# GpSimd's low half of u held for the third pair of one-hots, and selection lookups that read PSUM

**Trace summary.** The page is one execution under the profiler, slowest core; times in us unless marked ns, Lnnn a source line. Parts: engine busy times, 40 slices in busy tenths (PEclk is TensorE's granted clock), DMA queues, the critical chain, the costliest instruction groups (busy, mean ns, idle before and its releaser), DMA issues. The chain is left out here.

```text
span 2221.8 us, 29477 instructions
## 1 busy us (share of the span) xinstructions
PE 1951.5 (88%) x11347; PEld 1777.6 (80%) x11347; DVE 1521.3 (68%) x2531; ACT 882.8 (40%) x1749; POOL 790.2 (36%) x430
## 2 busy tenths in 40 slices
PE   4999589687889889899999988888729999999998
PEld 3999589487887679799999988888727888777776
DVE  3676645621413111698999989999637899888886
ACT  2355211123322022324443368888313344334333
POOL 0333041033430032376877755444521222222220
PEclk8999789688999899999999999999869999999999
DMA  4231100024634122368998978888989999999994
GB/s 130 59 84 42 46 1 1 34 85 123 204 119 152 48 72 76 103 248 294 347 372 302 348 244 313 327 310 324 382 326 365 401 397 400 399 399 397 399 401 162
DMA packets 211498, 512.97 MB, mean 231 GB/s; under 512 B 13216, under 2 KB 143008, under 8 KB 174496
## 3 DMA queue, kind: packets, MB, share of 16 engines
q1 hardware_dynamic: 172768, 259.43, 34.7%
q0 software_dynamic: 27648, 201.34, 23.1%
q10 hardware_dynamic: 10944, 50.34, 5.6%
HBM read 451.26 MB, written 59.80 MB: 230 GB/s over the span
## 5 line engine op out<-in xcount | busy, mean ns | idle before, releaser
L1737 POOL TENSOR_TENSOR ex_ulo<-ex_u,ex_uhi 128x1024 fp32r<-128x1024 f32 x128 | 331.4, 2594 | 275.0 <-ACT ex_uhi L1763 272.8
L1849 PE MATMUL ps<-xhi,ex_uhi 128*128 128x384 f32 x1024 | 357.4, 349 | 37.6 <-ACT ex_h L1792 25.9
L1849 PE MATMUL ps<-xlo,ex_uhi 128*128 128x384 f32 x1024 | 347.8, 340 | 0.0
L1849 PE MATMUL ps<-xhi,ex_ulo 128*128 128x384 f32 x1024 | 347.6, 339 | 0.0
L1476 POOL DMA_INDIRECT ga_ring<-in_uv,ga_idx x138 | 173.0, 1254 | 313.2 <-DVE po_acc_s L1502 170.7
L2149 PE MATMUL ps<-po_vhi,po_whi 128*128 128x512 f32 x768 | 239.1, 392 | 48.7 <-DVE po_wlo L2183 48.3
L2116 ACT CAST po_vhi<-po_v 128x1024 fp32r<-128x1024 f32 x128 | 133.7, 1046 | 324.3 <-DMA po_v<-in_peer_v 295.0
L2149 PE MATMUL ps<-po_vlo,po_whi 128*128 128x512 f32 x768 | 237.6, 391 | 0.0
L2149 PE MATMUL ps<-po_vhi,po_wlo 128*128 128x512 f32 x768 | 237.0, 390 | 0.0
L1849 PEld LDWEIGHTS ps<-xhi,ex_uhi 128*128 128x128 f32 x1024 | 197.0, 192 | 41.0 <-issue 28.2
L2149 PEld LDWEIGHTS ps<-po_vhi,po_whi 128*128 128x128 f32 x768 | 143.2, 188 | 84.3 <-issue 55.7
(11 more groups left out here) (396 smaller groups left out, 4209.4 us busy)
## 6 DMA issues: line engine op xcount, KB each, us to landing
ex_u<-in_uT SPq DMA_DIRECT2D x128, 512.0 KB, 5.7
po_v<-in_peer_v SPq DMA_DIRECT2D x64, 1024.0 KB, 10.7
acts<-ex_h ACTq DMA_DIRECT2D x64, 384.0 KB, 6.8
gates<-scores ACTq DMA_DIRECT2D x12, 2048.0 KB, 11.8
po_w<-acts SPq DMA_DIRECT2D x32, 768.0 KB, 12.6
po_g<-gates SPq DMA_DIRECT2D x32, 768.0 KB, 15.8
in_w_raw<-in_w_in SPq DMA_DIRECT2D x24, 512.0 KB, 4.1
at_cache<-in_cacheT SPq DMA_DIRECT2D x6, 1024.0 KB, 6.2
```

The costliest lines, as they stand in the source:

```text
L1737: pool.tensor_tensor(ulo[:, j % 3], u[:, j % 3], uhi[:, j % 3].bitcast(F32), ALU.subtract).then_inc(low, 1)
L1849: mm = pe.matmul(ps[:, j % 2, 0:ND], w[:, j % 3, k, :], x[:, k, :], start=(k == 0 and n == 0), stop=(k == KT - 1 and n == 2))
```

**Old kernel.**

| what | us |
|---|---|
| time, median of 3 (lowest to highest) | 2215.05 (2205.59 to 2224.82) |
| the profiled execution: its time, its span | 2223.56, 2221.8 |
| whole span: TensorE, VectorE, ScalarE, GpSimd busy | 1951.5, 1521.3, 882.8, 790.2 |
| 1060 to 1200 (selections, 140 us): TensorE, VectorE, ScalarE, GpSimd busy | 134.61, 138.25, 56.34, 108.57 |
| 1400 to 1480 (spread steps, 80 us): the same | 69.73, 80.00, 66.33, 40.28 |
| 1640 to 2200 (output, 560 us): the same | 522.84, 471.53, 216.56, 123.31 |
| L1948, 128x2048, 8 times | 28.7 (mean 3.590 each) |
| L1946, 128x2048, 8 times | 21.9 (mean 2.740 each) |
| L1502 into ps, one of two sources in PSUM, 128x1024, 92 times | 118.0 (mean 1.283 each) |
| L1737, GpSimd's low half, 128 times | 331.4 (mean 2.594, lowest 2.352) |

**Computes.**

```python
s = jnp.einsum('thpd,hpkd->thpk', q, keys).astype(F32)
sv, si = lax.top_k(s, PEER_TOPK)                       # 16 best of 128, in both lists
cand = sv[:, :, 0, :, None] + sv[:, :, 1, None, :]
cv, ci = lax.top_k(cand.reshape(N, PEER_HEADS, PEER_TOPK * PEER_TOPK), PEER_TOPK)
i1 = jnp.take_along_axis(si[:, :, 0], ci // PEER_TOPK, axis=-1)   # the lookups
i2 = jnp.take_along_axis(si[:, :, 1], ci % PEER_TOPK, axis=-1)
eidx = (i1 * PEER_NKEYS + i2).reshape(N, PEER_HEADS * PEER_TOPK)
gate = jax.nn.softmax(cv, axis=-1).reshape(N, PEER_HEADS * PEER_TOPK)
...
h = jax.nn.gelu(jnp.einsum('tkd,td->tk', u_tab[ib], xb).astype(F32))
return jnp.einsum('tk,tkd->td', (gb * h).astype(xb.dtype), v_tab[ib])
```

**Patch.** Two things. In the spread steps, GpSimd waits, before it makes the low half of `u[j+2]`, until VectorE has made all three pairs of one-hots of step `j`. And the two small tables that the lookups compare and multiply with, the list of digits and the list of positions, lie in PSUM banks 2 and 3 and no longer in SBUF; both banks are otherwise unused before the spread steps.

```diff
-        wheref = sb("wheref", [P, PH, 2, TOPK])
+        wheref = ps[:, 3, 0:PH * 2 * TOPK].rearrange("p (h q a) -> p h q a", q=2, a=TOPK)
+        digits = ps[:, 2, 0:TOPK + 1]
...
             for j in range(NKEY + 1):
+                if 0 <= j - FIRST_SPREAD < QUADS // PER_STEP:
+
+                    pool.wait_ge(hots, PER_STEP * (j - FIRST_SPREAD + 1))
                 if j + 2 < NKEY:
                     rest(j + 2)
...
             dve.memset(idle[:, :], 0.0)
+            dve.tensor_copy(digits, cst[:, C_IOTA:C_IOTA + TOPK + 1])
...
                     after(dve.tensor_tensor(eq, last(p2[:, q].bitcast(F32).unsqueeze(2), TOPK),
-                                            over(cst[:, C_IOTA + 1 - q:C_IOTA + 1 - q + TOPK], 1, nj), ALU.is_equal))
+                                            over(digits[:, 1 - q:1 - q + TOPK], 1, nj), ALU.is_equal))
                     after(dve.tensor_tensor(e4, e4, over(wheref[:, 0:nh, q, :], 2, TOPK), ALU.mult))
```

**Effect.** The kernel needs nearly the same time, 0.48% less.

| | us |
|---|---|
| time before, median of 20 (lowest to highest) | 2217.75 (2205.59 to 2226.78) |
| time after, median of 20 (lowest to highest) | 2203.47 (2193.43 to 2216.70) |
| ratio, 95% interval | 0.9952 (0.9937 to 0.9967), which is 10.6 us |

The medians differ by 14.3 us.

What follows compares the result with a forecast made beforehand. TensorE was taken to set the pace (134.6 of 140 us busy), VectorE nearly as full (138.3). Selections gave 8 us, spread steps and output stage nothing: 2215 - 8 = 2207 us, range 2186 to 2222.

Steps and rivals of the forecast that it cites:

- The wait and the collision: Spread steps and lookups: the new wait does not bind, counted nothing; lookups with PSUM tables stop stretching beside GpSimd, 16 us of VectorE.
- The way from VectorE's gain to TensorE: Selections: TensorE feels only the lag through ScalarE, which waits for the pick's dot; 8 us counted.
- 16 us of VectorE: Selections: lookups lose 10.5 us at L1948, 3.7 at L1946 and some 2 in the short ones.
- the immunity: Lookups: operations with one source in PSUM do not stretch beside GpSimd; the pick's addition keeps a mean of 1.283 us.
- Only: Selections: TensorE feels only the lag that reaches it through ScalarE, which hands over results late.
- The 8 us: Selections: TensorE's gain, from 5.4 us of waiting between 1060 and 1200 and perhaps as much again in the rest.
- its one measured input: Selections: 5.4 us of TensorE's waiting from 1060 to 1200 us, put down to ScalarE's late results.
- The wait does not bind: Spread steps: third pair of step j done at 1487.8, high half of u[j+2] at 1490.1; GpSimd starts as before, no gain.
- The loop of the prediction: Spread steps: after the first pair, ScalarE 4.7 us, GpSimd 2.8, rest of the first pair 0.6; 8.1 us, unchanged.
- the alternative: Spread steps: subtraction slips under the pick, TensorE's 1.0 us a step goes, 32 us, about 2175; over 1% faster 0.14.
- The output stage: Output stage after the spread steps: no gain counted.

**Why the prediction was right.**

The prediction was 2207 us from 2215, 8 us less, inside 1%. Measured were 10.6 us less by the ratio (0.9952, from 0.9937 to 0.9967). The wait and the collision came out as predicted. The way from VectorE's gain to TensorE was predicted in the main, with one part left out, and its size was a guess.

**The main cause: lookups that no longer collide with GpSimd.** A lookup is VectorE's comparison, product and sum at the end of a selection; GpSimd's subtraction makes the low half of u. With the PSUM tables alone, and no new wait, the kernel had a ratio of 0.9954 (0.993 to 0.9978), as much as with both parts. In the kernel before, a 2048-element comparison or product with two SBUF sources took from 2.28 to 4.41 us, the long ones beside GpSimd's subtraction; with one source in PSUM all 16 take 2.28 or 2.29, and all 16 overlap a subtraction. The prediction counted 16 us of VectorE from this, and the ten pairs went from 58.3 to 41.3 us, 17.0 less. It read the immunity from another operation, the pick's addition, whose mean of 1.283 us beside a busy GpSimd showed no stretch. The Trainium skill (SBUF — State Buffer, "Who interferes with whom") says that a VectorE instruction with two SBUF inputs contends with a GpSimd instruction that reads SBUF, and one with at most one SBUF input, outside the two-port modes, does not; the lookups' maxima of 4.4 us before and 2.29 us after agree.

**About half of VectorE's gain reaches the end.** The prediction said that TensorE feels only what comes through ScalarE, which in its fixed order stands at the dot of a pick (VectorE's sum, from which ScalarE makes a weight), and counted 8 of 16 us. ScalarE's wait for dots between 1060 and 1200 us fell from 26.9 to 4.1 us, TensorE's waits for ScalarE went, and the selections took 362.7 us of the profile and not 377.9. The route was tested by lengthening VectorE without any collision in what was added: with 4.6 us more behind each lookup TensorE idled 22.9 us behind ScalarE, and the time went to 1.007 (1.0046 to 1.0094).

"Only" was too strong. TensorE also waits for GpSimd's low half itself, and the stretched subtractions made that longer: from 925 to 1290 us 3.4 us in the kernel before, 4.9 with the new wait alone, 5.3 with ScalarE's weights made a step later, and 2.6 after the change. That is a term of 0.8 to 2.7 us that the prediction had at nothing.

**The 8 us were a guess at a share, and its one measured input was partly chance.** It rested on 5.4 us that TensorE waited for ScalarE from 1060 to 1200 us. Of these, 4.96 are one pause, and the lookup just ahead of it was not stretched (2.28 and 2.29 us): the last 8 us of VectorE's lateness were three small SBUF instructions of 3.04, 3.17 and 2.48 us beside subtractions. Earlier lookups had been stretched too, so the pause is not chance alone; but in the kernel with the new wait alone, whose lookups are as long, no pause behind ScalarE was above 1.8 us. The profile before was a long one: its selections measured 377.9 us, and 370.5 and 371.0 in the two other kernels with SBUF tables. So single profiles put the gain of the selections at 7.7 to 15.2 us, and the times at 10.6.

The idle time is not all of it. Of the 15.2 us between the two profiles, some 10.5 are TensorE's idle time (14.8 and 4.3) and some 4.8 are the busy time of the same 2049 matmuls (363.1 and 358.3). In the kernel before the granted clock fell to its lower level, 1.2 GHz, for 6.8 us from within the pause of 4.96 us and for 3.4 us from within one of 4.21; in the kernel after it stood at 2.4 GHz from 985 to 1290 us. The prediction had no term for the clock.

Whether VectorE's length or GpSimd's freedom matters more is mostly settled. With 1.7 us more behind each lookup, and GpSimd as free as after the change, VectorE's busy time in the selections was 346.1 us, the stretch 365.9 and the time 0.9977 (0.9955 to 0.9999): about half of the gain was given back by VectorE alone. Over the eight kernels measured the stretch follows VectorE's busy time: 330.5 to 333.2 and 362.7 to 362.9 (three of them), 346.1 and 365.9, 349.1 and 370.5, 352.8 and 371.0, 356.5 and 377.9, 383.5 and 393.0. Between the second and the third of these the tables' place changes too, and 3.0 us of VectorE come with 4.6 of the stretch; how much of this is TensorE's wait for GpSimd's low half (2.7 and 4.9 us) and how much chance stays open.

**The wait does not bind.** The prediction said that the third pair of one-hots of step `j`, on which GpSimd is made to wait, is done before the high half of `u[j+2]`, on which it waits anyway. After the change GpSimd's pause ended on that pair once, 6.5 us in the first spread step; in the other 31 steps the pair was done 2.25 to 2.30 us before the high half. The wait alone measured 0.998 (0.9953 to 1.0007), and from the third step on steps stayed 8.13 us apart, with the second comparison of the first pair at 2.87 us. The one binding wait was worth some 1.5 us, which the prediction had at nothing: the first three steps took 20.2 us and not 21.6. The loop of the prediction held: first pair done, 4.7 us of ScalarE up to the high half, GpSimd about 2.8, the rest of the pair.

**What was mis-sized: the alternative.** The prediction said that if the subtraction did slip under the pick, TensorE's waiting of 1.0 us a step would go, 32 us, to about 2175. With the wait moved to the third pair of the step after, it bound 32 times, the comparison took 0.68 us, and the kernel 2170.15 us, 0.979 (0.9755 to 0.9825) of before. The spread steps lost 37.1 us against the change, 1.3 us each, from 8.13 to 6.84. Of these, 30.3 are TensorE's idle time (32.2 us and then 1.9), as foreseen, and 6.9 are its busy time, 220.9 us and then 213.9 for almost the same matmuls at a granted clock of 1.00 and 0.99. So what TensorE was recorded as waiting understated what its own work leaves over. The second comparison's 2.87 us was 2.2 us of standing still. Its record shows it busy, as VectorE's 80.00 of 80 us from 1400 to 1480 with the change shows too, against 72.32 of 80 for more steps with the later wait.

**The output stage** was counted as unchanged, and took 557.2 us against 555.8, where eight profiles range up to 568.3.

**What to carry to other kernels.**

When VectorE and GpSimd work side by side, look at the spread between the minimum and the maximum of one shape. Here two durations of one shape (2.28 and 4.4 us, 0.68 and 2.87) were a collision that busy shares hide, and for the lookups one small operand moved to PSUM removed it. Before adding a wait to move work, read in the timeline when the event that it names happens against the event that already releases the work; here the named pair was 2.3 us too early in 31 of 32 steps, and naming the next one was worth 37 us in the profiled spread steps and 33 us between the medians (2203.47 and 2170.15). A lag on an engine that only feeds another one's fixed order can cost little at first and much later: 14.5 us more of VectorE cost 3.2 us, and the next 37.4 us cost 27.1. And look at what stands just ahead of a pause before putting it down to the instruction that is to be changed.

**What the runs showed of the hardware.**

The collision is a turn, not a shared rate. In the kernel before, a subtraction began at 1069.89 under a lookup's comparison (1068.65 to 1070.93), which took its usual 2.28 us; the subtraction took 3.29 and ended at 1073.18, 2.25 us behind the comparison's end, where alone it takes 2.40. The product that was recorded from 1070.96 ended at 1075.33, 2.15 us behind the subtraction's end, where alone it takes 2.29. The spread steps agree: GpSimd began at 1471.50 while a 0.68 us comparison ran and took 2.75 us; the next comparison was recorded from 1471.93 to 1474.80, 0.55 us past GpSimd's end at 1474.25, nearly its whole time alone. So each waited for the other to end. The same section of the Trainium skill (SBUF — State Buffer, "Who interferes with whom") calls the port pair that the two engines share an exclusive lock, and these rows agree. And the pick's product and addition, each with one source in PSUM, ran beside the subtraction at 1.21 and 1.28 us with GpSimd at its 2.40.
